# Experts of a two-block layer: two units of the second product also land in spare memory and are copied by GpSimd

**Trace summary.** The page is one execution under the profiler, slowest core; times in us unless marked ns, Lnnn a source line. Parts: engine busy times, 40 slices in busy tenths (PEclk is TensorE's granted clock), DMA queues, the critical chain, the costliest instruction groups (busy, mean ns, idle before and its releaser), DMA issues. The chain is left out here.

```text
span 3875.5 us, 37531 instructions
## 1 busy us (share of the span) xinstructions
PE 3349.4 (86%) x11902; PEld 1479.1 (38%) x11903; DVE 1928.0 (50%) x3967; ACT 694.3 (18%) x1614; POOL 971.4 (25%) x829
## 2 busy tenths in 40 slices
PE   7999999597899987999887987888878878898877
PEld 3346454332233322333225456543333333333333
DVE  5834233532333322233225227586676666676676
ACT  1012131010000000000003126422212222222222
POOL 1000000102221222012122014134444444444443
PEclk9999999799999999999998999999999999899998
DMA  9835443579999999296986201189999999999997
GB/s 329 286 123 201 142 141 127 219 263 408 371 359 362 361 408 364 69 383 266 397 318 225 82 7 44 45 355 380 421 421 415 412 419 413 419 405 417 413 421 331
DMA packets 194149, 1157.36 MB, mean 299 GB/s; under 512 B 25659, under 2 KB 27995, under 8 KB 74356
## 3 DMA queue, kind: packets, MB, share of 16 engines
q1 hardware_dynamic: 97140, 565.17, 37.7%
q0 software_dynamic: 80576, 564.05, 35.6%
q10 hardware_dynamic: 16320, 26.75, 2.2%
HBM read 1128.96 MB, written 48.68 MB: 304 GB/s over the span
## 5 line engine op out<-in xcount | busy, mean ns | idle before, releaser
L1176 PE MATMUL ps<-wt,e_xT 128*64 128x512 f32 x3200 | 741.7, 608 | 118.5 <-DMA wt<-in_w_exp 117.6
L2645 DVE SCALAR_TENSOR_TENSOR mod<-uv,mix 128x1024 f32<-128x1024 f32 x512 | 627.1, 1225 | 350.6 <-DMA uv<-in_peer_uv,q_picks 345.0
L2329 POOL DMA_INDIRECT uv<-in_peer_uv,q_picks x512 | 581.7, 1136 | 764.8 <-PE ps L2420 694.2
L2420 PE MATMUL ps<-uv,q_dg 128*128 128x512 f32 x1024 | 512.3, 656 | 140.2 <-ACT q_dg L2497 140.2
L2420 PE MATMUL ps<-uv,tri 128*128 128x512 f32 x1024 | 474.8, 618 | 75.0 <-ACT tri L2497 74.9
L1156 POOL COPY wt<-e_land 128x2048 f32<-128x2048 f32 x124 | 248.2, 2033 | 1006.3 <-PE ps L1176 953.3
L1176 PEld LDWEIGHTS ps<-wt,e_xT 128*64 128x64 f32 x3200 | 219.4, 139 | 599.1 <-issue 379.5
L2420 PEld LDWEIGHTS ps<-uv,q_dg 128*128 128x128 f32 x1024 | 209.7, 210 | 434.5 <-issue 434.5
L1176 PE MATMUL ps<-wt,e_aT 128*64 128x512 f32 x1600 | 354.2, 595 | 2.7 <-ACT e_aT L1229 2.7
L2420 PEld LDWEIGHTS ps<-uv,tri 128*128 128x128 f32 x1024 | 198.1, 197 | 347.5 <-issue 347.5
L474 PE MATMUL ps<-hT,wt 128*128 128x512 f32 x640 | 284.0, 599 | 0.0
(11 more groups left out here) (459 smaller groups left out, 3397.5 us busy)
## 6 DMA issues: line engine op xcount, KB each, us to landing
wt<-in_w_exp SPq DMA_DIRECT2D x260, 1024.0 KB, 19.5
e_land<-in_w_exp SPq DMA_DIRECT2D x124, 1024.0 KB, 24.3
wt<-in_w_in_units SPq DMA_DIRECT2D x15, 2048.0 KB, 11.8
mod<-in_w_mod_units SPq DMA_DIRECT2D x48, 512.0 KB, 5.7
scratch_xs<-const_zeros SPq DMA_DIRECT2D x8, 2080.0 KB, 9.5
mod<-in_w_ada_units SPq DMA_DIRECT2D x32, 512.0 KB, 7.9
p_ring<-in_w_in SPq DMA_DIRECT2D x7, 2048.0 KB, 9.4
e_xg<-scratch_xs ACTq DMA_DIRECT2D x104, 128.0 KB, 6.9
```

The lines of the kernel that those rows point to most:

```text
L1176: ins = nc.tensor.matmul(ps[64 * h:64 * h + 64, at, :], lhs[:, k % 4, 64 * (k // 4):64 * (k // 4) + 64], wt[:, u, a, h * W:(h + 1) * W], s ...
L2329: pool.indirect_dma_start(out=uv[:, slot(n), :, :].rearrange("p a d -> p (a d)"), out_offset=None, in_=A["peer_uv"], in_offset=bass.Indire ...
L2420: last = nc.tensor.matmul(acc(t)[:, c, :], dg(n), uv[:, slot(n), 1, c * W:(c + 1) * W], start=fresh, stop=closing)
L2645: dve.scalar_tensor_tensor(junk[:, n % 2, :], uv[:, slot(n), 0, :], 1.0, mix[:, tile_of(k), :], ALU.mult, ALU.mult, accum_out=ap[:, k % 2, ...
```

**Starting point.**

| what | before |
|---|---|
| time, median of 3 | 3872.64 us |
| the profiled execution's own time | 3877.25 us |
| its span in the trace | 3875.5 us |
| TensorE busy | 3349.4 us (86%) |
| GpSimd busy | 971.4 us (25%) |
| first and last matmul of the experts (L1176) starts at | 777.1 and 2031.2 us |
| matmuls of gate and up / of down | 3200 / 1600, 32 for one product of one block |
| GpSimd copies `wt<-e_land` (L1156) | 124, 248.2 us, 2033 ns each |
| loads straight into `wt` (L1124 and earlier) / into `land` (L1135) | 260 / 124, 1024 KB each |

**Reference program.**

```python
xb = xt[tok]
g = xb @ w_gate[e] + b_gate[e]
u = xb @ w_up[e] + b_up[e]
g = jnp.minimum(g, SWIGLU_LIMIT)
u = jnp.clip(u, -SWIGLU_LIMIT, SWIGLU_LIMIT)
act = (u + 1) * (g * jax.nn.sigmoid(SWIGLU_ALPHA * g))
return act @ w_down[e] + b_down[e]
```

**Patch.** Units 6 and 7 take the same way as units 8 to 11. Their landing place is the first 4 * D columns of `mod`, which the experts do not otherwise use until the end. The semaphores `s_cp` are now indexed by unit, GpSimd copies six units of an expert, and TensorE waits for GpSimd's copy of units 6 and 7. Before SyncE loads `mod` for the next stage it waits until the last copies out of it are done.

```diff
         land = sb("land", [P, 4, 2, D])
+        FROM = 6
+        extra = mod[:, 0:4 * D].rearrange("p (u k n) -> p u k n", u=2, k=2)
...
+        def landing(u):
+
+            return extra[:, u - FROM] if u < 8 else land[:, u - 8]
...
-        s_cp = [sem(f"cp{u}") for u in range(4)]
+        s_cp = {u: sem(f"cp{u}") for u in range(FROM, NUNIT)}
...
                     biases(e)
-                    for u in range(4, 8):
+                    for u in range(4, FROM):
                         unit(u)
-                    for u in range(4):
+                    for u in range(FROM, NUNIT):
                         sp.wait_ge(s_cp[u], e)
-                        sp.dma_start(land[:, u].rearrange("p k n -> p (k n)"),
-                                     A["w_exp"][bass.ds(e, 1)].rearrange("e u p n -> p (e u) n")[:, 8 + u, :]).then_inc(s_w[8 + u], 16)
+                        sp.dma_start(landing(u).rearrange("p k n -> p (k n)"),
+                                     A["w_exp"][bass.ds(e, 1)].rearrange("e u p n -> p (e u) n")[:, u, :]).then_inc(s_w[u], 16)
+                for u in range(FROM, 8):
+                    sp.wait_ge(s_cp[u], NE)
...
-                    for u in range(4):
-                        pool.wait_ge(s_w[8 + u], e * 16 + 16)
-                        pool.wait_ge(s_mm[8 + u], done * 2 + 2)
+                    for u in range(FROM, NUNIT):
+                        pool.wait_ge(s_w[u], e * 16 + 16)
+                        pool.wait_ge(s_mm[u], done * 2 + 2)
                         pool.sem_inc(s_go, 1)
-                        nc.gpsimd.tensor_copy(wt[:, 8 + u], land[:, u]).then_inc(s_cp[u], 1)
+                        nc.gpsimd.tensor_copy(wt[:, u], landing(u)).then_inc(s_cp[u], 1)
...
-                    if u < 8:
+                    if u < FROM:
                         pe.wait_ge(s_w[u], e * 16 + 16)
                     else:
-                        pe.wait_ge(s_cp[u - 8], e + 1)
+                        pe.wait_ge(s_cp[u], e + 1)
```

More of the change, by code:

```diff
@@ L1146, in _ @@
             def _(pool):
-                for u in range(4):
-                    pool.wait_ge(s_w[8 + u], 16)
+                for u in range(FROM, NUNIT):
+                    pool.wait_ge(s_w[u], 16)
                     pool.sem_inc(s_cp[u], 1)
```

**Forecast.** The weight stream was taken to bound runs of one-block experts, TensorE the experts of several blocks. The removed wait wins nothing and 7 x 2 = 14 us of copies are added: 3886 us, range 3868 to 3902.

**Outcome.** The kernel now needs 0.74% more time.

The kernel became slower: 3900.22 us (3896.01 to 3901.92, 4 runs) against 3872.85 us (3872.24 to 3878.70, 4 runs), a ratio of 1.0074 with a 95% interval of 1.0062 to 1.0086. The difference of the medians is 27.4 us; the span of the profiled execution grew from 3875.5 to 3900.2 us.

The account below looks back on a forecast made before the run.

Parts of the forecast that it names:

- the wait which the change removes: DMA queue, loads of units 6 and 7 waiting for the matmuls of the expert before: claimed to cost nothing.
- The reason given: After the longest expert, units 0 to 3 keep the engines busy until about 1646; a unit takes about 2.6 us.
- the queue's wait for the place of the next expert's unit 0: Head of the DMA queue: this wait, up to 112.2 us, stays and holds back everything behind it, landings too.
- in a run of one-block experts the copy is absorbed: Where the next wait is for the next expert's unit 0, about 13 us later, the 2.02 us copy adds nothing.
- the copy is paid where several blocks follow: Where TensorE is stream-bound up to unit 7 of an expert of several blocks, everything behind comes 2 us later.
- The count: Experts of several blocks: at most about 13, of which 7 were taken as reached stream-bound, at 2 us each.
- The strongest way to the other side: Units 6 and 7 hold up the stream at several-block experts, copy mostly hidden: near 3860 us; faster by over 0.2%: 0.12.

**Why the prediction was right, and where its sum was off.**

The main cause of the measured outcome: TensorE now has to wait for a 1.9 us copy by GpSimd between the landing of an up unit (units 4 to 7 are the weights of up) and its matmuls. It pays for this at ten places, where it has been waiting for each weight unit as it lands and then, after unit 7, has everything it needs for a while: in nine experts of several blocks, and in the last expert. With the same copies made but TensorE not waiting for them the kernel took 3870.36 us, as before; with the copies waited for it took 3900.22 us; with copies in halves 3886.29 us; with unit 7 copied twice 3929.14 us. The expert stage of the changed kernel is 23.6 us longer than before. The two profiled executions differ by 24.7 us and not 27.4; what is left outside the experts, 1.1 us there and 3.8 us by the medians, I can't place: the stages ahead of the experts were 5.7 us shorter and those behind them 6.8 us longer, and the start of the experts alone lies between 771.3 and 778.1 us in the seven traces.

Point by point:

- That the wait which the change removes, of the loads of units 6 and 7 for the matmuls of the expert before, costs nothing was right. Put back into the changed kernel it held 52 issues up by at most 1.4 us each, and the time was 3900.65 against 3900.22 us. The reason given, that earlier units keep the DMA engines busy meanwhile, fits this, but was looked at in one place only. Two of its figures were a little off: a unit takes 2.5 us at 413 GB/s and not 2.6, and units 0 to 3 behind the longest expert had landed at 1648.0 us by the trace and not at 1646. Nothing hangs on either.
- That the queue's wait for the place of the next expert's unit 0 stays and holds everything behind it back was right. The longest wait of the queue was 112.2 us before and 114.7 us after; the new landing places stood empty meanwhile.
- That in a run of one-block experts the copy is absorbed was right: the time from one block to the next was 32.8 to 33.4 us there in both kernels. After the copied units TensorE waits for the next expert's unit 0 anyway, and the stream brings it no later.
- That the copy is paid where several blocks follow was right in kind and also in the size of one copy: at the two of the ten places where no matmul was slow, the time from one block to the next grew by 1.90 and 1.87 us.
- The count was too small: I took 7 places of at most 13 experts of several blocks. By the issues of unit 0 in the trace before there are twelve such experts; nine of them are reached with TensorE waiting for each unit as it lands, and the end is a tenth place. The 7 was a guess, without a count of the places.
- The term of the sum that was left out: the matmuls behind a longer wait are slower. Before, the waits at these places were at most 1.6 us, and the granted clock there was 1.00. Now they are 3.4 to 3.8 us, and behind eight of the ten TensorE ran at a lower granted clock for a few us (0.80 to 0.88 in the mean from unit 6 to the end of the next down). That makes a step 2.3 to 3.6 us there, and not 2.0. The kernel before already showed the effect elsewhere: behind seven of its eight waits of about 3.6 us for weights the matmuls were slow. The 3200 matmuls of gate and up took 12.4 us more in sum, part of it hidden behind the next wait.

So the sum was 7 x 2 = 14 us, and the trace shows 22.0 us for nine steps and 3.6 us for the tenth, less about 2 us won back. Of the 25.6 us, ten copies of 1.89 are 18.9, unit 7 landing 0.1 us later in the mean is 1.1, and the remaining 5.6 I put down to the slower matmuls. The 3886 us that I gave as the likeliest was 14 us low; 3900.22 lies near the upper end of the range of 3868 to 3902.

The strongest way to the other side was that the old wait of units 6 and 7 holds the stream up by a microsecond or so. It had its premise: with that wait put back, issues were held for up to 1.4 us. It lacked the consequence, since the time did not change; an issue that joins transfers still under way can be late without its own transfer being late.

Behind a wait of 3.15 us, with unit 7 alone copied, the granted clock was 0.72 over 6 us, and the eight matmuls took 2.79 us instead of 1.94; behind one of 3.21 us they took 1.94. The Trainium skill, TensorE: Matmul & The Clock Gate, section "HAM oscillation — how this bites in real kernels", describes a kernel that waits for data between short bursts of matmuls and starts each burst at the lower of the two levels, 1.2 instead of 2.4 GHz. By that account a longer wait costs more than its own length; the trace agrees for the first of these waits, and not for the second.

**What to carry to other kernels.**

A buffer that lets a transfer start earlier is worth what the DMA engines would otherwise stand idle, not what the issuing queue waits: look whether the engines have earlier work when the issue is held, and whether the head of an in-order queue waits for something else. The copy out of such a buffer lies between landing and use; where the consumer waits for each landing in turn, find the places at which the last landing before a long stretch of computing is the copied one, count them, and multiply by the copy. Then look in the trace for waits of the length that TensorE's will have there, and add what the matmuls behind them lose. Here that was about 5.6 us on top of 18.9, behind waits that grew from 1.6 to 3.4 us and more.

**What the runs showed of the hardware.**

- The same eight matmuls of a unit took 1.94 us behind short waits and up to 3.68 us behind long ones. They took 2.4 us or more behind 7 of the 8 waits of over 3 us before the change, 15 of 18 with it, 12 of 18 with unit 7 alone copied, and 18 of 19 with unit 7 copied twice. With copies in halves, where the usual is 2.06 us, that was so behind 11 of 18 waits of 2.55 to 2.86 us. So the length of the wait alone doesn't say whether the matmuls behind it are slow.
- At the same place one copied unit (wait 3.15 us, 2.79 + 7.93 us for the matmuls behind it) could cost more than two, because with two the long wait falls on unit 6 and its slow matmuls run while unit 7 is still being copied.
- VectorE's multiplication of two SBUF operands (L1299 of the kernel before) took 2.17 us in the 31 of 50 cases in which it began while GpSimd copied, and 0.69 us in the other 19; its additions from PSUM kept 0.69 us beside a copy. The Trainium skill, GPSIMD Engine Reference, section "8. Key points", names this contention for VectorE instructions with two SBUF inputs; the trace agrees. What it costs the kernel no run here shows: the 31 slow cases were there before the change, and were 31 again with the two further copies made beside the path.
